# One block of scores for each tile of groups 0 and 1, over four PSUM banks, in an eight-core encoder kernel

## The diff under test

For groups 0 and 1 all eight score matmuls of a tile stand in one block, ahead of the projection of v, over banks 3 to 6. The transposes move to bank 2, which v's projection also uses, and bank 6 is shared with the weighted sums of half 0. ScalarE takes both exponentials in a row, ahead of k's root mean square. The weighted sums of both halves stand behind both masks, half 0 first, in all three groups. In groups 0 and 1 VectorE adds up half 0 ahead of the head sums of q. Waits follow the new sharing.

```diff
@@ -148,7 +148,9 @@
           fv(B_TAB, 1024).rearrange("p (a h t) -> p a h t", a=4, h=2), fv(B_TAB + 6400, 1024).rearrange("p (a h t) -> p a h t", a=4, h=2)]
     attn4 = bv(B_WB, 8192).rearrange("p (a t) -> p a t", a=4)
     attnP = attn4.rearrange("p a (f m) -> p a f m", f=16)
-    tbank = psb[3].bitcast(BF16)
+
+
+    tbank = psb[2].bitcast(BF16)
 
     ang = fv(B_QT, 784).rearrange("p (e w) -> p e w", w=8)
     angk = fv(B_QT + 3136, 784).rearrange("p (e w) -> p e w", w=8)
@@ -210,7 +212,7 @@
 
     GORDER = [0, 1, 2, 3, -1, -2, 4, -3, -4] + list(range(5, 16))
     GSEQ = [(0, 0), (0, 2), (0, 1), (0, 3), (1, 0), (1, 2), (1, 1), (1, 3)] + [(i, tb) for i in range(2, 16) for tb in range(NT)]
-    GBANK = [0, 1, 2, 3, 4, 5] + [(k - 6) % 4 for k in range(6, 64)]
+    GBANK = [0, 1, 3, 2, 4, 5] + [(k - 6) % 4 for k in range(6, 64)]
 
     def q_slot(m):
         return (m % 4 if ENT[m][0] == 2 else m % 8) * 128
@@ -317,21 +319,19 @@
                                       stop=(kc == 7), tile_position=(0, r0))
             return mm
 
-        def scores(m, half):
-            g, t = ENT[m]
+        def scores(m):
             i = KI[m]
-            for prr in range(2):
-                pr = 2 * half + prr
+            s0 = q_slot(m)
+            for pr in range(4):
                 for hh in range(2):
                     rows = slice(64 * hh, 64 * hh + 64)
-                    out = psb[4 + hh][:, prr * 256:prr * 256 + 256]
-                    s0 = q_slot(m)
+                    out = psb[3 + 2 * hh + pr // 2][:, (pr % 2) * 256:(pr % 2) * 256 + 256]
                     if m % 8 == 7:
                         mm = e.matmul(out[:, 0:128], lhsT=kT[i % 2][rows, pr, :], rhs=qT[rows, pr, s0:s0 + 128], start=True, stop=True)
                         mm = e.matmul(out[:, 128:256], lhsT=kT[i % 2][rows, pr, :], rhs=qT[rows, pr, 0:128], start=True, stop=True)
                     else:
                         mm = e.matmul(out, lhsT=kT[i % 2][rows, pr, :], rhs=qT[rows, pr, s0:s0 + 256], start=True, stop=True)
-            mm.then_inc(sem("at_st"), 1)
+            mm.then_inc(sem("at_st"), 2)
 
         def scores2(m):
             i = KI[m]
@@ -365,7 +365,7 @@
             if k == 4:
                 e.wait_ge(sem("at_exp"), 2 * NK)
             if k >= 6:
-                e.wait_ge(sem("g_sig"), k - 3 if k >= 10 else k - 5)
+                e.wait_ge(sem("g_sig"), k - 3 if k >= 10 else (1, 2, 4, 4)[k - 6])
             for kc in range(8):
                 mm = e.matmul(psb[GBANK[k]], lhsT=gw_of[i][:, kc, :], rhs=hT[:, kc, tok(tb)], start=(kc == 0), stop=(kc == 7))
             mm.then_inc(sem("g_mm"), 1)
@@ -398,17 +398,18 @@
                 if g == 2:
                     scores2(m)
                 else:
-                    scores(m, 1)
+                    if m >= 1:
+                        e.wait_ge(sem("acc_a"), m)
+                    scores(m)
             if 0 <= n - 1 < NE and HASK[n - 1]:
                 g, t = ENT[n - 1]
                 if t == 0:
                     e.wait_ge(sem("wv%d" % g), 16)
+
+                e.wait_ge(sem("ev_q"), n)
                 if KI[n - 1] >= 1:
-                    e.wait_ge(sem("v_cp"), KI[n - 1])
+                    e.wait_ge(sem("ev_k"), KI[n - 1])
                 project(2, wb[VW[g]], True, n - 1).then_inc(sem("v_mm"), 1)
-            if am and HASK[m] and ENT[m][0] < 2:
-                e.wait_ge(sem("at_exp"), 2 * KI[m] + 1)
-                scores(m, 0)
             if 0 <= n + 1 < NE:
                 g, t = ENT[n + 1]
                 if t == 0:
@@ -427,6 +428,7 @@
                 e.wait_ge(sem("rope_q"), n + 1)
                 if n >= 1:
                     e.wait_ge(sem("ev_q"), n)
+                    e.wait_ge(sem("v_cp"), KI[n])
                 if n >= 2:
                     e.wait_ge(sem("ev_k"), KI[n - 1])
                 for pr in range(4):
@@ -438,21 +440,19 @@
                 if n == NE:
                     e.wait_ge(sem("ev_q"), NE)
                     e.wait_ge(sem("ev_k"), i)
+                    e.wait_ge(sem("v_cp"), NK)
                 for pr in range(4):
                     mm = e.transpose(tbank[:, 512 + pr * 128:512 + pr * 128 + 128], kn[i % 2][:, pr * 128:pr * 128 + 128], ident)
                 mm.then_inc(sem("t_k"), 1)
             if am:
                 e.wait_ge(sem("mask_b"), min(KI[m + 1], 32))
-                if ENT[m][0] == 2:
-                    e.wait_ge(sem("mask_a"), KI[m + 1])
                 e.wait_ge(sem("v_cp"), KI[m + 1])
-                if m >= 1:
-                    e.wait_ge(sem("acc_b"), m)
-                weigh(m, 1)
                 e.wait_ge(sem("mask_a"), KI[m + 1])
                 if m >= 1:
                     e.wait_ge(sem("acc_a"), m)
+                    e.wait_ge(sem("acc_b"), m)
                 weigh(m, 0)
+                weigh(m, 1)
 
 
         def gates(i):
@@ -653,15 +653,15 @@
             e.wait_ge(sem(lnsem), i + 1)
             e.activation(out=rs[i % 2], in_=rs[i % 2], func=AF.Exp, scale=-0.5).then_inc(sem(lnsem + "r"), 1)
 
-        def expo(m, half):
+        def expo(m):
             i = KI[m]
-            nq = 128 if ENT[m][0] == 2 else 256
-            e.wait_ge(sem("at_st"), 2 * i + 2 - half)
+            e.wait_ge(sem("at_st"), 2 * i + 2)
             if m >= 1:
-                e.wait_ge(sem("at_a" if half == 0 else "at_b"), m)
-            st = ps_all[:, 4 * 512:6 * 512].rearrange("p (h r n) -> p h r n", h=2, r=2)
-            pv = p_of(half, i, ENT[m][0])
-            e.activation(out=pv[:, :, :, 0:nq], in_=st[:, :, :, 0:nq], func=AF.Exp, scale=0.125).then_inc(sem("at_exp"), 1)
+                e.wait_ge(sem("at_a"), m)
+                e.wait_ge(sem("at_b"), m)
+            st = ps_all[:, 3 * 512:7 * 512].rearrange("p (h x r n) -> p h x r n", h=2, x=2, r=2)
+            for half in (1, 0):
+                e.activation(out=p_of(half, i, ENT[m][0]), in_=st[:, :, half, :, :], func=AF.Exp, scale=0.125).then_inc(sem("at_exp"), 1)
 
         def expo2(m):
             i = KI[m]
@@ -705,11 +705,9 @@
             if am and ENT[m][0] == 2:
                 expo2(m)
             elif am:
-                expo(m, 1)
+                expo(m)
             if 0 <= n < NE and HASK[n]:
                 rms(n, KI[n], "ln_k", "red_k", "sc_k", ss_k, rs_k)
-            if am and ENT[m][0] < 2:
-                expo(m, 0)
             if 0 <= n - 1 < NE and HASK[n - 1]:
                 i = KI[n - 1]
                 e.wait_ge(sem("v_mm"), i + 1)
@@ -937,6 +935,9 @@
                 i = KI[n - 2]
                 e.wait_ge(sem("t_k"), i + 1)
                 e.tensor_copy(out=kT[i % 2], in_=tbank[:, 512:1024].rearrange("p (a t) -> p a t", a=4)).then_inc(sem("ev_k"), 1)
+            both = 0 <= n - 3 < NE and ENT[n - 3][0] < 2
+            if both:
+                add_up(n - 3, 0)
             if 0 <= n < NE:
                 head_sums(n, sq_q, ss_q, "sq_q", "ln_q", "red_q")
             if 0 <= n - 3 < NE:
@@ -950,7 +951,7 @@
                 pv = ptj[KI[m] % 2].rearrange("p s (h c) -> p s h c", h=4)
                 mb = mask_of(m).rearrange("p (o u n) -> p o u n", o=1, u=1).broadcast_to([128, 2, 4, 128])
                 e.tensor_tensor(out=pv, in0=pv, in1=mb, op=ALU.mult).then_inc(sem("mask_a"), 1)
-            if 0 <= n - 3 < NE:
+            if 0 <= n - 3 < NE and not both:
                 add_up(n - 3, 0)
             if 0 <= n < NE and HASK[n]:
                 scaled(KI[n], 1, rs_k, kn, "ln_kr", "t_k", "sc_k")
```

## The computation

```python
h = rmsnorm(x, norm1_w[l])
proj = h @ w_in[l]
q, k, v, conv_in, gate_logits = jnp.split(proj, split_at, axis=-1)
q = partial_rope(rmsnorm(q.reshape(B, S, 3, 8, 64), q_norm_w[l]), cos, sin)
k = partial_rope(rmsnorm(k.reshape(B, S, 3, 8, 64), k_norm_w[l]), cos, sin)
for g, (window, dilation) in enumerate(((128, 1), (512, 4), (2048, 16))):
    # s = q k^T / 8 in a band of +-64 strided keys, p = exp(s - m), o = p v / sum(p)
    o_g, lse_g = dilated_window_attention(q[:, :, g], k[:, :, g], v[:, :, g], dilation, window // (2 * dilation))
mix = jax.nn.softmax(jnp.stack(lses, axis=0), axis=0)
attn = jnp.sum(mix[..., None] * jnp.stack(outs, axis=0), axis=0)
# then: conv mixer, gates, output projection, residual, and a SwiGLU channel mixer
```

## The kernel as it stood

| what | value |
|---|---|
| median of 3 runs | 1178.94 us |
| the profiled execution's own time | 1178.55 us |
| span of its slowest core (all: 1172.7 to 1177.0 us) | 1177.0 us |
| busy share of TensorE (PE), VectorE (DVE), ScalarE (ACT), GpSimd (POOL) | 95%, 54%, 36%, 32% |
| share of the last-ending chain on PE | 89% |
| L333, the score matmuls of groups 0 and 1, first and last start | 109.0 and 348.2 us |
| busy in 240 to 300 us: PE, DVE, ACT, POOL | 59.53, 50.02, 37.11, 40.69 us |
| granted TensorE clock in 240 to 300 us | 1.00 |

### One profiled run, no edit

The page is one execution under the profiler, slowest core; times in us unless marked ns, Lnnn a source line. Parts: engine busy times, 40 slices in busy tenths (PEclk is TensorE's granted clock), DMA queues, the critical chain, the costliest instruction groups (busy, mean ns, idle before and its releaser), DMA issues.

```text
span 1177.0 us, 19687 instructions; the slowest of 8 cores (1172.7 to 1177.0 us)
## 1 busy us (share of the span) xinstructions
PE 1117.8 (95%) x6219; PEld 552.8 (47%) x6336; DVE 635.1 (54%) x870; ACT 429.2 (36%) x742; POOL 374.8 (32%) x515
## 2 busy tenths in 40 slices
PE   4898999899989998988999999999999999999998
PEld 1343555555556664543444444444444444444443
DVE  5454777788888997479245775121332122332134
ACT  3634666566656886455412223111001111001100
POOL 1004766666664887341045544000000000000000
PEclk9999999999999999998999999999999999999999
DMA  8933140600020003213762237833101233000025
GB/s 196 235 57 50 18 80 2 108 2 2 2 46 2 2 2 51 35 19 55 122 127 72 72 100 124 134 65 54 28 1 27 54 62 56 1 1 1 1 90 197
DMA packets 39540, 69.17 MB, mean 59 GB/s; under 512 B 19984, under 2 KB 20624, under 8 KB 37136
## 3 DMA queue, kind: packets, MB, share of 16 engines
q0 software_dynamic: 11808, 38.34, 19.3%
q1 hardware_dynamic: 27632, 29.56, 9.0%
HBM read 93.64 MB, written 8.39 MB: 87 GB/s over the span
## 4 chain that ended last, share of the span: by engine, by line
PE 89%; DMA 2%; issue 2%; ACT 2%; DVE 2%; POOL 2%; ACTq 0%; SPq 0%; DVEq 0%; POOLq 0%
PE ps_all L314 20%; PE ps_all L580 13%; PE ps_all L596 13%; PE ps_all L575 13%; PE ps_all L370 9%; PE ps_all L548 4%; PE ps_all L358 3%; PE ps_all L515 2%; PE ps_all L521 2%; DMA arena<-xb 2%; PE ps_all L333 1%; PE ps_all L302 1%; PE ps_all L316 1%; PE ps_all L433 1%; DVE arena L846 1%
## 5 line engine op out<-in xcount | busy, mean ns | idle before, releaser
L314 PE MATMUL ps_all<-arena 128*128 128x512 bf16 x1063 | 255.2, 383 | 5.8 <-DVE arena L921 2.6
L1083 DVE TENSOR_TENSOR arena<-ps_all,arena 128x512 bf16<-128x512 f32 x88 | 60.8, 691 | 235.4 <-PE ps_all L580 235.4
L801 ACT ACTIVATE arena<-ps_all 128x512 f32<-128x512 f32 x88 | 52.5, 597 | 356.6 <-PE ps_all L575 356.5
L314 PEld LDWEIGHTS ps_all<-arena 128*128 128x128 bf16 x1112 | 123.7, 120 | 101.0 <-issue 15.5
L580 PE MATMUL ps_all<-arena 128*128 128x512 bf16 x690 | 165.1, 379 | 0.7
L575 PE MATMUL ps_all<-arena 128*128 128x512 bf16 x690 | 164.8, 379 | 0.9 <-issue 0.2
L596 PE MATMUL ps_all<-arena 128*128 128x512 bf16 x690 | 151.7, 379 | 0.7
L370 PE MATMUL ps_all<-arena 128*128 128x512 bf16 x471 | 108.0, 389 | 7.3 <-ACT arena L757 6.6
L1105 DVE TENSOR_TENSOR arena<-ps_all,arena 128x512 f32<-128x512 f32 x96 | 66.4, 692 | 85.7 <-PE ps_all L596 85.7
L575 PEld LDWEIGHTS ps_all<-arena 128*128 128x128 bf16 x704 | 68.9, 98 | 83.4 <-issue 0.9
L596 PEld LDWEIGHTS ps_all<-arena 128*128 128x128 bf16 x704 | 68.9, 98 | 83.1
(11 more groups left out here) (144 smaller groups left out, 1393.5 us busy)
## 6 DMA issues: line engine op xcount, KB each, us to landing
arena<-w_fi POOLq DMA_DIRECT2D x22, 512.0 KB, 6.3
arena<-w_a POOLq DMA_DIRECT2D x9, 1024.0 KB, 11.0
arena<-xb SPq DMA_DIRECT2D x32, 256.0 KB, 2.9
outT<-arena SPq DMA_DIRECT2D x32, 256.0 KB, 2.3
arena<-xb SPq DMA_DIRECT2D x3, 2048.0 KB, 12.5
arena<-w_fo POOLq DMA_DIRECT2D x22, 256.0 KB, 7.8
arena<-arena SPq DMA_DIRECT2D x128, 32.0 KB
arena<-w_g POOLq DMA_DIRECT2D x15, 256.0 KB, 3.7
```

The lines of the kernel that those rows point to most:

```text
L314: mm = e.matmul(psb[bank], lhsT=hT[:, kc, toks], rhs=w[:, kc, :], start=(kc == 0), stop=(kc == 7))
L1083: e.tensor_tensor(out=aT[tb][:, fi, :], in0=psb[2 * (nf % 2) + 1], in1=sgf[nf % 2], op=ALU.mult).then_inc(sem("ffn_a"), 1)
```

## Expected

TensorE bounds groups 0 and 1 at 7.41 us a tile; a 7.7 us ring then adds about 0.3 us a tile, some 9 us over 32 tiles. Forecast 1188 us, range 1178 to 1199.

## On the chip

Slower: a run takes 3.2% more time than it did.

The changed kernel takes 1217.56 us (median of 4 runs, 1216.53 to 1218.5) against 1179.08 us for the kernel before in the same comparison: a ratio of 1.0322, 95% interval 1.0309 to 1.0334, slower by 38 us.

A forecast was written before the change was run, and what follows sets the result against it.

The forecast's parts named there:

- What bounds the kernel: Groups 0 and 1: TensorE bounds the kernel, busy 59.53 of 60 us, with 7.41 us a tile before the change.
- the slack ahead of the weighted sums: TensorE's weighted sums, formerly buffered by half 1's sums, all wait for VectorE's mask of half 0; the slack disappears.
- About 0.25 us saved a tile by one block of scores in place of two: TensorE: dropping the second block and its matmul-size switch saves about 0.25 us a tile, leaving 7.15 us of own work.
- The ring through k's root, 7.7 us: Weighted sums, scores, both exponentials, k's root, scaled copy, mask: estimated 7.7 us a tile against 7.41 before.
- A second ring on VectorE, through the additions ahead of q's head sums, about as long in group 1: VectorE, additions ahead of q's head sums: a ring about as long as the one through k's root in group 1.
- Group 2: Sums of half 1 now wait for the additions of half 0 also: 0 to 2 us.
- v's copy: On ScalarE, now holding up the transposes: should just be in time.
- The strongest way to a faster kernel: TensorE's queue hides 0.5 us of the ring and 0.25 us a tile comes through: about 1171 us; chance of faster 0.18.

## Looking back

### Why the prediction had the direction right and the size wrong

**The main cause.** The change is 38 us slower (1179.08 to 1217.56 us) mainly because VectorE now adds up the weighted sums of half 0 ahead of q's head sums. That closes a ring: q's scaled copy, q's rotation and half 1's mask on GpSimd, half 0's mask on VectorE (which ends 0.55 us behind GpSimd's), the weighted sums on TensorE, the addition, q's head sums, the addition of half 1, q's next scaled copy. It takes 8.29 us in group 0 and 8.69 to 8.77 in group 1, where a tile took 7.38 and 7.42. The kernel before with this one move took 1210.6 us (ratio 1.030), with steps of 8.18 and 8.58 us; the changed kernel with both additions taken off q's chain took 1195.3 us, so 22 of the 38 us are back. The other 16 us go for the most part (some 12, by 7.78 us in 33 tiles where it was 7.38 and 7.42) to a second, shorter ring, through k's root mean square behind both exponentials; it sets the tile once the first ring is gone.

**What bounds the kernel: right.** The prediction said that TensorE bounds groups 0 and 1 at 7.41 us a tile and that the slack ahead of the weighted sums is nil. The step was 7.38 and 7.42, and TensorE's idle time ahead of the weighted sums rose from 3.4 to 35.3 us.

**About 0.25 us saved a tile by one block of scores in place of two: nearly right.** From the last matmul in front of a block to the first behind it went 0.636 us before and 0.854 us after, against 0.216 us between two matmuls of a projection. So two blocks cost 0.84 us a tile and the one costs 0.64: 0.20 us less. The Trainium skill, in "TensorEngine Tiling (Array Packing)", section "Key Properties", says that switching the tiling mode drains TensorE. The trace agrees: one switch into 64-row matmuls and out again less is worth 0.20 us here.

**The ring through k's root, 7.7 us: right in size, wrong in its place.** The prediction took the ring from the weighted sums over the scores, both exponentials, k's root, k's scaled copy and VectorE's mask as the longest, at 7.7 us. It exists: with the additions off q's chain it is what remains, and a tile takes 7.78 us (in its parts 2.71, 0.82, 1.82, 0.78, 0.61, 1.04). But in the changed kernel it was the second. Putting k's root back between the exponentials changed nothing there (1216.4 us), and gave 5 to 7 us only once GpSimd's mask was cut to 16 columns (the steps of both groups 5.2 us shorter together, ratio 1.0135 to 1.0075). That the sum came so close is in part luck, since two errors of opposite sign stand in it: VectorE's mask takes 0.68 us alone where 0.86 was booked, and 0.36 us from its end to the weighted sums was left out.

**A second ring on VectorE, through the additions ahead of q's head sums, about as long in group 1: the step that failed.** The prediction saw that this ring closes, but put it on VectorE, gave no sum for it, and has GpSimd in no ring. Three things were missing. First, q's chain goes on from VectorE to GpSimd: the rotation (1.37 us) and half 1's mask (2.12 us) stand behind q's scaled copy, in GpSimd's order. Second, the addition must wait for the weighted sums of half 0, 0.78 us behind their start, which in turn wait 0.44 us behind the mask's end. Third, the only length that the prediction has for VectorE's mask is 0.86 us, from one row; in the changed kernel its median was 1.27 us and its longest 1.49, since it gets almost nowhere while GpSimd's mask runs. With these in, the ring is 8.3 us in group 0 and 8.7 to 8.8 in group 1, and 16 x 0.91 + 16 x 1.27 = 35 us, with some entries at the borders of the groups the measured 38. The forecast was 0.3 us a tile, where 0.91 and 1.27 us were lost.

**Group 2, and v's copy.** The prediction had 0 to 2 us for group 2, whose weighted sums now wait for both additions; its steps took 1.1 us more. V's copy, which holds up the transposes, was forecast to be just in time. By the view of waits it was, with 0.8 us in all; by the starts it was a little late: in 21 of 32 tiles the transposes stand 0.25 us behind its end, and 0.38 us (median) behind the matmul in front, against 0.22 before. In the changed kernel that costs nothing, since the weighted sums behind them wait for VectorE's mask anyway.

**The strongest way to a faster kernel.** The prediction gave 1171 us for it, if the ring is 0.5 us shorter than its sum and 0.25 us are saved in each of 32 tiles. No kernel here came near; even with GpSimd's mask cut and k's root between the exponentials it took 1187.9 us. The saving of 0.20 us a tile could have been worth some 6 us.

### What to carry to other kernels

When an instruction is moved ahead on an engine that is not the bottleneck, ask what stands behind it, and follow that over every engine until it comes back to what the moved instruction waits for: the sum of that ring, not the engine's busy share (VectorE's was 54%), is the new bound on a tile. Undo one link at a time; a link of the second-longest ring is worth nothing until the longest is cut, as k's root shows (0, then 5 to 7 us). And take an instruction's time in a ring from its end against what holds it, not from one row of its length: it may be as long as the work of another engine lets it be.

### What the runs showed of the hardware

VectorE's mask (two bf16 inputs in SBUF) makes almost no progress while GpSimd's mask (the same form), which started first, runs, and GpSimd's is not slowed by it. In the first four rows, where VectorE's starts 0.3 to 1.3 us ahead of GpSimd's end, it ends 0.55 us behind that end; in the last they hardly meet, and it has the length that it has alone, 0.68 us:

| kernel | GpSimd's mask ends | VectorE's starts, ends | its length |
|---|---|---|---|
| before | 290.70 | 290.39, 291.25 | 0.86 |
| changed | 303.68 | 302.75, 304.23 | 1.48 |
| changed, k's root between | 298.18 | 297.06, 298.73 | 1.67 |
| before, additions first | 290.29 | 289.00, 290.84 | 1.84 |
| changed, additions off q's chain | 299.31 | 299.22, 299.90 | 0.68 |

GpSimd's own length stayed between 2.110 and 2.136 us in the kernel before, the changed one and the one with k's root between. In the other direction, the first instruction of k's rotation on GpSimd took 0.87 us where it met the end of VectorE's mask (303.64), against 0.43 for the same form for q (300.19). The Trainium skill, in "SBUF — State Buffer", section "Who interferes with whom", says that a VectorE instruction with two SBUF inputs contends with a GpSimd instruction that reads SBUF. The table agrees, and shows how far: VectorE's mask ends 0.55 us behind GpSimd's, which is all but 0.13 us of its own 0.68, however long the two overlap. It depends on which starts first: with the head sums of q back in front of the addition of half 0, VectorE's mask once started 0.14 us ahead of GpSimd's (359.17 and 359.31); it took 0.73 us and GpSimd's 2.57.

A hand-over also has a price that the ring pays: 0.44 us from the end of VectorE's mask to TensorE's weighted sums (304.23 to 304.67), and 0.21 us from VectorE's scaled copy to GpSimd's rotation (299.98 to 300.19).
